# The last job's weight splits and the final affine steps move from POOL to VectorE

## The edit

In the last job VectorE computes all four remainders of the weights, in the order that the loop has, in place of POOL for the first three. In the final normalisation VectorE does the product and the sum for all eight tiles; before, POOL did both for tiles 0 to 3 and the sum for tile 4. The affine steps of tiles 0 to 3 are put between the steps of the last job's own rows. POOL keeps the indirect transfers. Two semaphores go away.

```diff
@@ -569,14 +567,9 @@
                                              skip_group_check=True)
                 last.then_inc(s_tile, 1)
 
-            def down(j, n, width, end=False):
+            def down(j, n, width):
                 h, k0 = down_unit(n)
-                if not end:
-                    pe.wait_ge(s_lo, j * DN + n + 1)
-                elif n < PARTS:
-                    pe.wait_ge(s_end_lo, n + 1)
-                else:
-                    pe.wait_ge(s_lo, j * DN + 1)
+                pe.wait_ge(s_lo, j * DN + n + 1)
                 pe.wait_ge(s_alo, j * GU + k0 + 4)
                 if n == 0:
                     pe.wait_ge(s_biased, biased(j - 1, 2))
...
@@ -1075,16 +1068,14 @@
                 if u > 0:
                     act_rest(final, u - 1)
                 times_sigmoid(final, u, FINAL)
+                if u % 2 == 0 and u > 0:
+                    down_rest(final, u // 2 - 1)
                 if u >= GU - EARLY:
                     seen = tile_stats(u - (GU - EARLY))
             act_rest(final, GU - 1)
             variance(0, EARLY, seen)
             tile_stats(EARLY)
-            down_rest_n = DN - 1
-            ve.wait_ge(s_hi, final * DN + DN)
-            h, k0 = down_unit(down_rest_n)
-            ve.tensor_tensor(w_parts[:, 1, down_rest_n % PARTS], raw[:, GU // 2 + h, k0:k0 + 4],
-                             w_parts[:, 0, down_rest_n % PARTS].bitcast(F32), ALU.subtract).then_inc(s_lo, 1)
+            down_rest(final, DN - 1)
             scales(1, 0, EARLY)
             for i in range(EARLY + 1, NT):
                 seen = tile_stats(i)
...
@@ -1094,28 +1085,26 @@
             ve.scalar_tensor_tensor(end_rows, b_row[:, :], gate_next[:, 0:1], end_rows, ALU.mult, ALU.add)\
               .then_inc(s_end_sums, 1)
             scales(2, EARLY, NT)
+            ve.wait_ge(s_gb2, 32)
+
+            def affine(i):
+
+                ve.wait_ge(s_xn, NT + i + 1)
+                ve.tensor_tensor(fin[:, i], fin[:, i], gb2[:, 0], ALU.mult).then_inc(s_gx, 1)
+                ve.wait_ge(s_gx, NT + i + 1)
+                ve.tensor_tensor(fin[:, i], fin[:, i], gb2[:, 1], ALU.add).then_inc(s_end_tile[i], 1)
+
+            affine(0)
+            affine(1)
             ve.wait_ge(s_end_sums, 1)
             last_rows(0)
-            ve.wait_ge(s_gb2, 32)
-
-            def times_g(i):
-                ve.wait_ge(s_xn, NT + i + 1)
-                ve.tensor_tensor(fin[:, i], fin[:, i], gb2[:, 0], ALU.mult).then_inc(s_gx, 1)
-
-            def plus_b(i):
-                ve.wait_ge(s_gx, NT + i - EARLY + 1)
-                ve.tensor_tensor(fin[:, i], fin[:, i], gb2[:, 1], ALU.add).then_inc(s_end_tile[i], 1)
-
-            times_g(EARLY)
+            affine(2)
             seen = last_rows(1)
             variance(NT, NT + 1, seen)
-            times_g(EARLY + 1)
+            affine(3)
             scales(3, NT, NT + 1)
-            plus_b(EARLY + 1)
-            times_g(EARLY + 2)
-            plus_b(EARLY + 2)
-            times_g(EARLY + 3)
-            plus_b(EARLY + 3)
+            for i in range(EARLY, NT):
+                affine(i)
             ve.wait_ge(s_xn, NT + NT + 1)
             ve.tensor_tensor(end_rows, end_rows, gb2[:, 0], ALU.mult).then_inc(s_end_g, 1)
             ve.wait_ge(s_end_g, 1)
...
@@ -1221,14 +1210,6 @@
                 rows(j + 1)
             add_rows(final)
 
-            def down_rest(n):
-                h, k0 = down_unit(n)
-                po.wait_ge(s_hi, final * DN + n + 1)
-                apart(po)
-                po.tensor_tensor(w_parts[:, 1, n % PARTS], raw[:, GU // 2 + h, k0:k0 + 4],
-                                 w_parts[:, 0, n % PARTS].bitcast(F32), ALU.subtract).then_inc(s_end_lo, 1)
-
-            down_rest(0)
             for s in s_sum:
                 po.wait_ge(s, added(final))
                 apart(po)
...
@@ -1237,16 +1218,6 @@
             po.indirect_dma_start(out=end_rows, out_offset=None, in_=sum_rows[:, :],
                                   in_offset=bass.IndirectOffsetOnAxis(ap=idx_next[0:P, 0:1], axis=0))\
               .then_inc(s_end_gather, 16)
-            down_rest(1)
-            down_rest(2)
-            po.wait_ge(s_gb2, 32)
-            for i in range(EARLY):
-                po.wait_ge(s_xn, NT + i + 1)
-                po.tensor_tensor(fin[:, i], fin[:, i], gb2[:, 0], ALU.mult).then_inc(s_end_pool, 1)
-                po.wait_ge(s_end_pool, i + 1)
-                po.tensor_tensor(fin[:, i], fin[:, i], gb2[:, 1], ALU.add).then_inc(s_end_tile[i], 1)
-            po.wait_ge(s_gx, NT + 1)
-            po.tensor_tensor(fin[:, EARLY], fin[:, EARLY], gb2[:, 1], ALU.add).then_inc(s_end_tile[EARLY], 1)
             po.wait_ge(s_end_rows, 1)
             po.wait_ge(s_out, 16 * NT)
             po.indirect_dma_start(out=out[:, :],
```

More of the change, by code:

```diff
@@ L267, in build_program @@
         s_gb2, s_out = sem("s_gb2"), sem("s_out")
-        s_end_lo = sem("s_end_lo")
         s_end_gather, s_end_scatter = sem("s_end_gather"), sem("s_end_scatter")
@@ L271, in build_program @@
                                                     sem("s_end_rows"))
-        s_end_pool = sem("s_end_pool")
         s_end_tile = [sem(f"s_end_tile{i}") for i in range(NT)]
@@ L639, in _ @@
             for n in range(DN):
-                down(final, n, FINAL, True)
+                down(final, n, FINAL)
         @block.scalar
```

## What the kernel has to compute

```python
def expert_ffn(xb, w_gu, b_gu, w_dn, b_dn):
    h = xb @ w_gu + b_gu
    g = jnp.minimum(h[..., 0::2], SWIGLU_LIMIT)
    up = jnp.clip(h[..., 1::2], -SWIGLU_LIMIT, SWIGLU_LIMIT)
    glu = g * jax.nn.sigmoid(SWIGLU_ALPHA * g)
    return ((up + 1.0) * glu) @ w_dn + b_dn

def layer_norm(x, g, b):
    mu = jnp.mean(x, axis=-1, keepdims=True)
    xc = x - mu
    var = jnp.mean(xc * xc, axis=-1, keepdims=True)
    return xc * lax.rsqrt(var + LN_EPS) * g + b

h = moe_ffn(x, ...)                                  # sum over 4 experts, times the gates
x = layer_norm(DEEPNORM_ALPHA * x + h, ffn_ln_g, ffn_ln_b)
```

## The kernel as it stood

| | before |
|---|---|
| median time of three runs | 1587.16 us |
| time of the profiled execution | 1585.18 us |
| its span in the profile | 1583.4 us |
| mean granted TensorE clock | 0.973 |
| TensorE (PE) busy | 1489.3 us |
| VectorE (DVE) busy | 898.0 us |
| ScalarE (ACT) busy | 585.9 us |
| GpSimd (POOL) busy | 397.0 us |

### One profiled run, no edit

One profiled execution on the slowest core, in us unless ns is written; L12 is line 12 of the kernel. 1 busy time (PEld: TensorE's weight loads), 2 busy tenths in 40 slices (PEclk: granted clock), 3 DMA queues, 4 the chain that ended last, 5 costly groups with the idle time before them and its releaser, 6 DMA issues.

```text
span 1583.4 us, 45788 instructions
## 1 busy us (share of the span) xinstructions
PE 1489.3 (94%) x18000; PEld 1362.1 (86%) x18000; DVE 898.0 (57%) x1768; ACT 585.9 (37%) x1031; POOL 397.0 (25%) x543
## 2 busy tenths in 40 slices
PE   7839999999999999999999999999999999999970
PEld 6729999999999999888899998889999998888860
DVE  4755444555555555544555545555566666666578
ACT  3522333333333433333343333334444444444332
POOL 1331101222112122211222222122223222222236
PEclk9959999999999999999999999999999999999985
DMA  8877777998888998888899989889999999999962
GB/s 285 289 287 224 265 260 272 334 323 290 287 298 316 326 337 296 305 305 305 316 347 333 310 310 310 311 322 359 359 364 368 369 369 369 369 368 368 367 225 117
DMA packets 243586, 496.22 MB, mean 313 GB/s; under 512 B 17477, under 2 KB 26933, under 8 KB 243408
## 3 DMA queue, kind: packets, MB, share of 16 engines
q1 hardware_dynamic: 227696, 451.89, 79.4%
q0 software_dynamic: 15840, 43.57, 10.8%
HBM read 460.10 MB, written 35.39 MB: 313 GB/s over the span
## 4 chain that ended last, share of the span: by engine, by line
PE 79%; DVE 7%; DMA 7%; issue 3%; ACT 2%; SPq 1%; POOL 0%; POOLq 0%; ACTq 0%; DVEq 0%
PE pair L567 50%; PE pair L586 7%; DMA raw<-w_dn 6%; PE pair L588 6%; PE pair L587 6%; PE pair L598 5%; DVE w_parts L979 2%; PE pair L553 2%; PE pair L466 1%; ACT w_parts L743 1%; PE pair L441 1%; PE pair L539 1%; DVE end_stats L1045 1%; DMA x_t<-x 1%; SPq L341 0%
## 5 line engine op out<-in xcount | busy, mean ns | idle before, releaser
L567 PE MATMUL pair<-x_cols,raw 128*64 128x132 f32 (+7 forms) x13824 | 938.3, 274 | 3.5 <-issue 3.5
L567 PEld LDWEIGHTS pair<-x_cols,raw 128*64 128x64 f32 (+1 forms) x13824 | 923.7, 149 | 17.0 <-issue 16.2
L979 DVE TENSOR_TENSOR w_parts<-raw,w_parts 128x2048 fp32r<-128x2048 f32 x124 | 283.6, 2287 | 71.1 <-ACT w_parts L743 71.1
L1196 POOL DMA_INDIRECT sum_rows<-y_rows,idx_cur x64 | 119.9, 1873 | 737.2 <-issue 717.5
L732 ACT ACTIVATE sig<-inner 128x160 f32<-128x160 f32 (+1 forms) x256 | 85.3, 333 | 586.1 <-DVE inner L1006 585.6
L743 ACT ACTIVATE w_parts<-raw 128x2048 fp32r<-128x2048 f32 x128 | 244.0, 1906 | 104.6 <-DMA raw<-w_dn 82.7
L1006 DVE TENSOR_SCALAR inner<-pair,bias_cur 128x160 f32<-128x160 f32 (+1 forms) x256 | 97.3, 380 | 290.4 <-PE pair L567 289.0
L586 PE MATMUL pair<-w_parts,act_parts 128*128 128x512 f32 x512 | 208.2, 407 | 13.7 <-DVE act_parts L973 9.4
L588 PE MATMUL pair<-w_parts,act_parts 128*128 128x512 f32 x512 | 201.6, 394 | 0.0
L587 PE MATMUL pair<-w_parts,act_parts 128*128 128x512 f32 x512 | 201.6, 394 | 0.0
L586 PEld LDWEIGHTS pair<-w_parts,act_parts 128*128 128x128 f32 x512 | 97.2, 190 | 39.5 <-issue 14.5
(11 more groups left out here) (150 smaller groups left out, 904.7 us busy)
## 6 DMA issues: line engine op xcount, KB each, us to landing
raw<-w_gu SPq DMA_DIRECT2D x256, 1024.0 KB, 13.1
raw<-w_dn SPq DMA_DIRECT2D x128, 1024.0 KB, 15.1
b_row<-b_dn SPq DMA_DIRECT2D x32, 512.0 KB
x_t<-x SPq DMA_DIRECT2D x8, 512.0 KB, 8.1
x_rows<-x_t SPq DMA_DIRECT2D x8, 512.0 KB, 6.6
sum_rows<-y_rows SPq DMA_DIRECT2D x8, 512.0 KB, 4.3
b_tail<-b_dn SPq DMA_DIRECT2D x128, 32.0 KB
fin<-sum_rows SPq DMA_DIRECT2D x8, 512.0 KB, 12.8
```

The costliest lines, as they stand in the source:

```text
L567: last = pe.matmul(ub[r][c:c + group, t * SLOTS:t * SLOTS + width], w[:, k, t, c:c + group], x_cols[:, k, 0:width], start=t == 0 and k == ...
L979: ve.tensor_tensor(w_parts[:, 1, n % PARTS], raw[:, GU // 2 + h, k0:k0 + 4], w_parts[:, 0, n % PARTS].bitcast(F32), ALU.subtract).then_inc ...
L1196: po.indirect_dma_start(out=to[:, :], out_offset=bass.IndirectOffsetOnAxis(ap=idx_cur[0:m, part:part + 1], axis=0), in_=y_rows[0:m, part, ...
```

## Measured

Faster: a run takes 0.5% less time than it did.

The changed kernel takes 1578.86 us (median of six runs, 1578.13 to 1581.42) where the kernel before, on the same chip, takes 1586.76 us (1585.62 to 1588.27): a ratio of 0.995, 95% interval 0.994 to 0.996, or 7.9 us less.

A forecast was written before the change was run, and what follows sets the result against it. VectorE was taken to set the end of the last 70 us: 26 us of stalls less 17.9 us added gave 8 us, walked in order 6.7, with 0.4 us allowed for the gather; predicted 1580.9 us, range 1577.8 to 1584.0.

The forecast's parts named there:

- VectorE stands still while POOL computes: Last job and final normalisation: stalls removed, 12.6 us at three splits, about 13 us in six or seven normalisation instructions.
- the work added: VectorE takes over three splits of 2.29 us and nine products and additions of 1.22 us, together 17.9 us.
- the balance of 8 us: Last job and normalisation: 26 us of stalls removed less 17.9 us of work added to VectorE, before waits.
- ScalarE's splits and sigmoids: At the last job's splits: they take some gain back; last remainder of the activations moves from 1538.7 to about 1534.
- Behind that point: After the last remainder: 1.2 us tiles without stalls, last tile's addition ending at about 1568.3 where it was 1575.0.
- the gather of the sums: It goes out earlier, beside the last weights; 0.4 us allowed for that.
- transfer and scatter: After the last tile's addition: the output's transfer and the last scatter follow as before.
- The prediction's rival: Delays stay with VectorE, carrying 17.9 us more, some 5 us into waits; about 1600 us; chance of slower 0.03.

## Afterwards

### Why the prediction was right, and where it was too small

The main cause: with POOL reading SBUF beside it, a VectorE instruction with two SBUF inputs stands still until POOL's ends. VectorE's rows in the kernel before show it, beside 4.47 us for the first of them; alone, these lines take 0.29, 0.28, 0.17, 1.28, 0.17, 0.16 and 1.22 us. (The third is an addition of a constant and has one input.)

```profile
1521.48 4.41 DVE L973 TENSOR_TENSOR act_parts<-act,act_parts 128x128 fp32r<-128x128 f32 x1 [0.91 <-ACT act_parts L737]
...
1530.26 4.45 DVE L1010 SCALAR_TENSOR_TENSOR up_gate<-inner 128x112 f32<-128x112 f32 x1
...
1548.21 2.22 DVE L1054 TENSOR_SCALAR end_norm<-end_norm 128x4 f32<-128x4 f32 x1
1550.35 3.44 DVE L1094 SCALAR_TENSOR_TENSOR x_rows<-b_row,gate_next,x_rows 128x1024 f32<-128x1024 f32 x1
...
1553.91 2.09 DVE L1061 SCALAR_TENSOR_TENSOR end_norm<-end_norm 128x4 f32<-128x4 f32 x1
...
1562.79 2.10 DVE L1061 SCALAR_TENSOR_TENSOR end_norm<-end_norm 128x1 f32<-128x1 f32 x1
...
1565.95 3.36 DVE L1103 TENSOR_TENSOR fin<-fin,gb 128x1024 f32<-128x1024 f32 x1
```

Before the change this cost VectorE 12.5 us beside POOL's three subtractions of the last job's weights (the splits) and 13.4 us in the normalisation, on the path that sets the end; doing all of POOL's arithmetic itself costs it 6.9 and 11.0 us. That leaves 5.6 and 2.4 us. In the traces the last job, from ScalarE's first split of the weights to the last remainder of the activations, became 5.76 us shorter (27.17 to 21.41), and the rest, up to VectorE's last addition on a tile of the output, 2.42 us (36.29 to 33.87). The kernel went from 1586.76 to 1578.86 us. When POOL was given three subtractions of 128x2048 again, whose results nobody used, the changed kernel took 1591.54 us, 12.7 more. When it was given eight products and a sum of 128x1024 in the normalisation, also for nobody, it took 1594.96 us, 16.1 more.

- The prediction said that VectorE stands still while POOL computes, 12.6 us at the splits and about 13 in the normalisation, as six or seven instructions of 2.0 us. Summed over the rows of the kernel before, an instruction's length beside POOL less its length alone: 4.18 + 4.12 + 4.17 = 12.47 us at the splits; 2.05 + 2.16 + 1.92 + 0.78 + 0.33 + 1.94 + 2.14 + 2.03 = 13.35 us in the normalisation, in eight instructions, of which two were held for under 1 us. Right in mechanism and size. The cause held in one point more narrowly than it was put: with constants written by POOL at the same places instead, 3.67 us each time, the time was 1579.96 us and nothing stalled.
- It put the work added at 3 x 2.29 + 9 x 1.22 = 17.9 us. Those lengths came out to the hundredth.
- From the balance of 8 us it went down to 6.7, and with the gather to 6.3. This is the step that was mis-sized. It held that ScalarE's splits and sigmoids would take some of the gain back at the splits, and put the last remainder of the activations 4.7 us earlier; from ScalarE's first split it was 5.76 us earlier. VectorE's wait for ScalarE behind its fifth unit was there before, 0.91 us, and stayed, 0.79 us: it was no new loss. Behind that point it had 2.0 us more, against 2.42. Up to that last addition the forecast was 6.7 us and the traces have 5.76 + 2.42 = 8.2 us. The predicted time, 1580.9 us, was 2.0 us above the measured one: by the medians the gain was 7.9 us where it had 6.3, and the other 0.4 us is its base, 1587.16 us from three runs of the kernel before, where six give 1586.76.
- It allowed 0.4 us for the gather of the sums that now starts beside the last weights. The changed kernel shows no such loss in its trace. With the splits alone moved, ScalarE did wait 1.35 us for the second half of the weights. Whether the gather did that is not shown: it started 1.39 us behind ScalarE's first split there, and 1.40 us behind it in the run with POOL's spare products in the normalisation, where ScalarE's second split shows no such wait.
- It took transfer and scatter to stay as they were. They came 0.45 us shorter: the last tile's transfer took 2.60 us instead of 3.01. It took 2.60 or 2.61 us in all four traces that have the new division of the affine steps and 3.01 or 3.02 us in both that have the old one, so it goes with the normalisation's part of the change; that the even spacing of the stores does it was not tested.
- The prediction's rival, that the delays were VectorE's own, would stay, and would bring the kernel to about 1600 us, had no support: in the changed kernel no VectorE instruction of the last 63 us is longer than it is alone.
- The halves: with the splits alone moved the kernel took 1582.15 us, 5.1 less than before, and its normalisation lasted 36.33 us as before (36.29). The traces give the normalisation 2.4 to 2.5 us (36.29 and 36.33 to 33.87) and the end 0.4 us. The medians leave 3.3 us for the two together (1582.15 to 1578.86). With the splits alone moved, ScalarE's wait of 1.35 us lengthened the profiled execution; how much of it is in that median is not known. The order of the affine steps among the last rows is not needed to explain it, as the stalls less the added work already give the 2.42 us; that order was not tried by itself.

### What to carry to other kernels

An engine's rows should be read beside those of its neighbour: where one line has 0.28 us in some rows and 4.4 us in others, and the long ones end with a POOL instruction, the helper can cost the engine more than it saves. The price here of a POOL instruction that reads SBUF was most of its own length, put on VectorE (4.1 to 4.2 of 4.55 us, about 2.0 of 2.34), and VectorE doing the work itself took half of that length (2.29 and 1.22 us). That holds where VectorE is on the path that sets the end and has an instruction of two SBUF inputs to run; beside statistics and reads of PSUM POOL's work cost nothing. Off the path it should cost nothing either, which no run here tried. Here the balance of stalls removed and work added came closer (8.0 us for the 8.2 of the traces) than the forecast's 6.7 us, which discounted it.

### What the runs showed of the hardware

- Which VectorE instructions stand still beside a reading POOL: products, sums and differences of two SBUF operands, whatever their size (128x4 took 2.09 us in place of 0.17). Statistics of 128x512 kept 0.67 to 0.69 us and the combination with PSUM as an input 0.74 us.
- An addition of a constant over 128x4 in SBUF took 2.22, 2.24 and 2.33 us beside POOL and 0.17 alone, though it has one input; over 128x1 it took 0.15 us beside POOL too. By the Trainium skill, VectorE: DVE Perf Modes, section "Mode 2×_2P — use both read ports for one tensor", an instruction with one operand in SBUF can read it through both ports where its outermost non-unit dimension is even, or odd and equal for source and destination; that fits the 4. Why the one over 128x1 was not held is not shown, and no run here varied the number otherwise.
- It goes both ways. POOL's products of 128x1024 take 2.34 us and, beside VectorE's, 3.2 to 3.3 us: it waits in turn for an instruction of 1.22 us. In these rows the two take turns, and neither runs at its own pace.
- POOL writing 128x2048 constants takes 1.84 us (3.67 for two) and leaves VectorE alone.
